# Two-layer hybrid decoder trunk: the compressed branch's first layer in plain fp32 over four groups of 32 columns, and the gate columns joined to the K and V block

### What does this kernel compute?

```python
proj = x @ w_in[i]                       # 1024 x (3*512 + 512 + 6*128 + 24)
(b_g, c_g, h, q, kc, vc, k_s, v_s, k_w, v_w, gates) = jnp.split(proj, split_points, axis=-1)

def _compress(a, pe, w1, b1, w2, b2):    # a: 2 groups x 256 tokens x 64; once for kc, once for vc
    ...                                  # 15 blocks of 32 tokens, stride 16, per group
    blocks = (blocks + pe).reshape(B, G, nc, CMP_LEN * dk)     # 30 rows of 2048
    return jax.nn.gelu(blocks @ w1 + b1) @ w2 + b2             # w1: 2048 x 256, w2: 256 x 64

g = jax.nn.sigmoid(gates.astype(jnp.float32))                  # 8 heads x 3 branches
out = g[..., 0:1] * unchunk(o_c) + g[..., 1:2] * unchunk(o_s) + g[..., 2:3] * unchunk(o_w)
```

### Which lines change?

The first layer of the compressed branch reads w1 from the raw buffers as plain fp32, and the blocks as plain fp32 too, with no high and low halves. Step k of 16 writes to partitions 32*(k%4) to 32*(k%4)+32 of the PSUM bank, so that four partial sums stand in four groups of 32 partitions (30 in use, two filled with zero blocks). The transposes of the hidden rows become matmuls with four stacked identities, which also add the four partial sums. TensorE itself now releases the raw buffers of units 7, 8, 10 and 11, and these units take no ring slots. The gate columns stand behind the 256 columns of the K and V block (280 in all), in the ring slot of unit 4 for k = 0 to 6 and in a small buffer for k = 7; the gates come out by token, so the exponential goes straight to `egate` and the two transposes go.

```diff
@@ -53,8 +53,12 @@
     return (L * NU + u) % RAWS
 
 
+def split_no(L, u):
+    return L * (NU - 4) + u - sum(w < u for w in W1_U[0] + W1_U[1])
+
+
 def slot_of(L, u):
-    return (L * NU + u) % SLOTS
+    return split_no(L, u) % SLOTS
 
 
 N_ATT = 13
...
@@ -81,6 +86,7 @@
         seen = (np.arange(NBLK)[None] * 16 + 31) <= (p + P * t)[:, None]
         c[:, C_MA + NBLK * t:C_MA + NBLK * (t + 1)] = np.where(seen, 0.0, MASKED)
         c[:, C_M01 + NBLK * t:C_M01 + NBLK * (t + 1)] = seen
+    c[:, C_Q:C_Q + NG * NBLK] = np.tile(np.eye(32), (4, 1))[:, 0:NG * NBLK]
     pos = p[:, None] // NBLK
     c[:, C_BM:C_BM + NH] = NPAIR * (pos % NG) + pos // NG == np.arange(NH)[None]
     c[:, C_BLK:C_BLK + 2] = (p[:, None] // HEAD == np.arange(2)[None]) / HEAD
...
@@ -168,8 +174,7 @@
         step_par = sb("step_par", [P, 2, 2, 2, 4])
         par = sb("par", [P, 56])
         gate_w = sb("gate_w", [P, KT, NGATE])
-        gate_wh = sb("gate_wh", [P, KT, NGATE], f32r)
-        gate_wl = sb("gate_wl", [P, KT, NGATE], f32r)
+        kw_last = sb("kw_last", [P, 2, 256 + NGATE], f32r)
 
         qkv = sb("qkv", [P, TT, 20 * HEAD])
         ln_par = qkv[:, :, :].rearrange("p t f -> p (t f)")[:, 0:2 * D_MODEL].rearrange("p (a f) -> p a f", a=2)
...
@@ -180,14 +185,12 @@
         ffn_y = work[:].rearrange("p (s v c n) -> p s v c n", s=2, v=2, c=2)
         w2 = sb("w2", [P, 2, 2, HEAD])
         b2 = sb("b2", [1, 2, HEAD])
-        egateT = sb("egateT", [NGATE, SEQ])
         egate = sb("egate", [P, TT, NGATE])
         kTh = sb("kTh", [P, 2, SEQ], f32r)
         kTl = sb("kTl", [P, 2, SEQ], f32r)
 
-        blocks = [part[:, :, :].rearrange("p t f -> p (t f)")[:, 480 * kv:480 * (kv + 1)]
-                  .rearrange("p (j b) -> p j b", j=NJ) for kv in range(2)]
-        hid = sb("hid", [NG * NBLK, CMP_HID])
+        blocks = [part[:, kv, :].rearrange("p (j b) -> p j b", j=NJ) for kv in range(2)]
+        hid = sb("hid", [P, CMP_HID])
         hx = sb("hx", [P, 2, 2 * NBLK])
         hu = sb("hu", [P, 2, 2 * NBLK])
         ht = sb("ht", [P, 2, 2 * NBLK])
...
@@ -292,11 +291,14 @@
             return (L * NU + u) // RAWS + 2 * i
 
         def slot_round(L, u, i=0):
-            return (L * NU + u) // SLOTS + i
+            return split_no(L, u) // SLOTS + i
 
         def unit_used(eng, L, u, i=0):
 
             eng.wait_ge(slot_free[slot_of(L, u)], CREDIT + slot_round(L, u, i) + 1)
+
+        def raw_used(eng, L, u):
+            eng.wait_ge(split_done[raw_of(L, u)], CREDIT + raw_round(L, u) + 1)
 
         def split_hi(act, L, u, i=0):
             act.wait_ge(raw_in[raw_of(L, u)], 16 * (raw_round(L, u, i) + 1))
...
@@ -304,9 +306,18 @@
             nc.scalar.activation(ring_hi[slot_of(L, u)][:], raw[raw_of(L, u)][:], ACT.Copy).then_inc(hi_done, 1)
 
         def split_lo(eng, L, u, i=0):
-            eng.wait_ge(hi_done, L * NU + u + 6 * i + 1)
+            eng.wait_ge(hi_done, split_no(L, u) + 6 * i + 1)
             eng.tensor_tensor(ring_lo[slot_of(L, u)][:], raw[raw_of(L, u)][:], ring_hi[slot_of(L, u)][:].bitcast(fp32),
                               ALU.subtract).then_inc(split_done[raw_of(L, u)], 1)
+
+        def kw_pieces(L):
+
+            slot, src = slot_of(L, 4), raw[raw_of(L, 4)][:].rearrange("p (k n) -> p k n", k=KT)
+            halves = [r[slot][:, 0:(KT - 1) * (256 + NGATE)].rearrange("p (k n) -> p k n", k=KT - 1) for r in (ring_hi, ring_lo)]
+            return [([h[:, :, 0:256] for h in halves], src[:, 0:KT - 1, :]),
+                    ([h[:, :, 256:] for h in halves], gate_w[:, 0:KT - 1, :]),
+                    ([kw_last[:, a, 0:256] for a in range(2)], src[:, KT - 1, :]),
+                    ([kw_last[:, a, 256:] for a in range(2)], gate_w[:, KT - 1, :])]
 
         def bcast(ap, axis, shape):
             return ap.unsqueeze(axis).to_broadcast(shape)
...
@@ -452,12 +463,21 @@
                                                bank[2 + t][:].rearrange("p (a b f) -> p b a f", a=2, b=2)[:, b], ACT.Copy)
                 ins.then_inc(qkv_copied, 1)
 
+            def split_kw_hi(L):
+                act.wait_ge(raw_in[raw_of(L, 4)], 16 * (raw_round(L, 4) + 1))
+                act.wait_ge(slot_free[slot_of(L, 4)], CREDIT + slot_round(L, 4))
+                act.wait_ge(gate_in, 16 * (L + 1))
+                for (hi, _), src in kw_pieces(L):
+                    ins = nc.scalar.activation(hi, src, ACT.Copy)
+                ins.then_inc(hi_done, 1)
+
             def copy_kw(L, t):
 
                 if t == 0:
-                    act.wait_ge(proj_done, 4 * L + 3)
+                    act.wait_ge(proj_done, 3 * L + 3)
                 else:
                     unit_used(act, L, 4)
+                nc.scalar.activation(egate[:, t, :], bank[4 + t][:, 256:256 + NGATE], ACT.Exp, scale=-1.0).then_inc(gates_in, 1)
                 nc.scalar.activation(kv_slots(t)[:, :, 2, :], bank[4 + t][:, 0:256].rearrange("p (b f) -> p b f", b=2),
                                      ACT.Copy).then_inc(qkv_copied, 1)
 
...
@@ -483,10 +503,10 @@
 
             def copy_hidden(L, kv):
 
-                unit_used(act, L, W1_U[kv][1])
+                raw_used(act, L, W1_U[kv][1])
                 if kv:
                     act.wait_ge(hidT_done, 2 * L + 1)
-                nc.scalar.activation(hid[:], bank[2 + kv][0:NG * NBLK, 0:CMP_HID], ACT.Copy).then_inc(hid_copied, 1)
+                nc.scalar.activation(hid[:], bank[2 + kv][:, 0:CMP_HID], ACT.Copy).then_inc(hid_copied, 1)
 
             def tanh(L, kv):
                 act.wait_ge(tanh_in, 2 * L + kv + 1)
...
@@ -611,21 +629,13 @@
                         ffn_par[:, :, v].rearrange("p s c k -> p k s c"),
                         bank[6][:, 0:176].rearrange("p (k v s c) -> p k v s c", k=4, v=2, c=2)[:, :, v], ACT.Copy)
                 nc.scalar.activation(par[:], bank[6][:, 176:232], ACT.Copy).then_inc(par_ready, 1)
-                split_hi(act, L, 8)
                 copy_kw(L, 0)
                 split_hi(act, L, 9)
                 copy_kw(L, 1)
-                act.wait_ge(proj_done, 4 * L + 4)
-                nc.scalar.activation(egateT[:], bank[7][0:NGATE, 0:SEQ], ACT.Exp, scale=-1.0).then_inc(gates_in, 1)
-                split_hi(act, L, 10)
                 copy_c(L, 0)
                 for b, (dst, src) in enumerate(((qTh[:, 0:2, :], bank[6]), (qTh[:, 2:4, :], bank[7]), (kTh[:], bank[0]))):
                     act.wait_ge(qkT_done, 4 * L + b + 1)
                     nc.scalar.activation(dst.rearrange("p i n -> p (i n)"), src[:], ACT.Copy).then_inc(qkT_hi, 1)
-                for kv in range(2):
-                    act.wait_ge(blocks_in, 2 * L + kv + 1)
-                    nc.scalar.activation(blocks_h[kv], blocks[kv], ACT.Copy).then_inc(blocks_hi, 1)
-                split_hi(act, L, 11)
                 conv_init(L, 0)
                 exps(L, 0)
                 copy_hidden(L, 0)
...
@@ -1036,10 +1046,11 @@
                     masks()
                 else:
                     x_low(L, XT_BANK, 1, xT_hi, xT_lo[1])
-                split_lo(V, L, 4)
-                dve.wait_ge(gate_hi, L + 1)
-                V.tensor_tensor(gate_wl[:], gate_w[:], gate_wh[:].bitcast(fp32), ALU.subtract).then_inc(gate_lo, 1)
-                for u in (5, 6, 7, 8):
+                dve.wait_ge(hi_done, split_no(L, 4) + 1)
+                for (hi, lo), src in kw_pieces(L):
+                    ins = V.tensor_tensor(lo, src, hi.bitcast(fp32), ALU.subtract)
+                ins.then_inc(split_done[raw_of(L, 4)], 1)
+                for u in (5, 6):
                     split_lo(V, L, u)
                 dve.wait_ge(par_ready, L + 1)
                 for t in range(TT):
...
@@ -1050,27 +1061,23 @@
                     dve.wait_ge(qkT_hi, 3 * L + b + 1)
                     V.tensor_tensor(dst.rearrange("p i n -> p (i n)"), src[:], hi.rearrange("p i n -> p (i n)").bitcast(fp32),
                                     ALU.subtract).then_inc(qkT_copied, 1)
+                V.memset(part.rearrange("p t (j b) -> p (t j) b", j=NJ)[:, :, NG * NBLK:32], 0.0)
                 dve.wait_ge(qkT_done, 4 * L + 4)
                 for kv in range(2):
                     tok = bank[1][:, 256 * kv:256 * (kv + 1)].rearrange("p (g c r) -> p r g c", g=NG, r=8)
                     for half in range(2):
                         pos = par[:, 24 + 16 * kv + 8 * half:32 + 16 * kv + 8 * half]
-                        ins = V.tensor_tensor(blocks[kv][:, 8 * half:8 * half + 8, :].rearrange("p r (g c) -> p r g c", g=NG),
+                        ins = V.tensor_tensor(blocks[kv][:, 8 * half:8 * half + 8, 0:NG * NBLK].rearrange("p r (g c) -> p r g c", g=NG),
                                               tok[:, :, :, half:half + NBLK],
                                               pos.unsqueeze(2).unsqueeze(3).to_broadcast([P, 8, NG, NBLK]), ALU.add)
                     ins.then_inc(blocks_in, 1)
-                for kv in range(2):
-                    dve.wait_ge(blocks_hi, 2 * L + kv + 1)
```

(66 more changed lines are left out.)

### What does the profiler show before the change?

The page is one execution under the profiler, slowest core; times in us unless marked ns, Lnnn a source line. Parts: engine busy times, 40 slices in busy tenths (PEclk is TensorE's granted clock), DMA queues, the critical chain, the costliest instruction groups (busy, mean ns, idle before and its releaser), DMA issues.

```text
span 699.5 us, 11208 instructions
## 1 busy us (share of the span) xinstructions
PE 682.2 (98%) x4310; PEld 601.3 (86%) x4310; DVE 519.2 (74%) x762; ACT 370.1 (53%) x556; POOL 95.4 (14%) x54
## 2 busy tenths in 40 slices
PE   8999999999999999999999999999999999999995
PEld 5899999888998888888778999987889888888884
DVE  4675768878897777777796467697859877777756
ACT  5664535413875666655346443553248566666630
POOL 0000020230361111110000000204105511111001
PEclk9999999899999999999999999999999999999999
DMA  9982443332865555555348243523357855555301
GB/s 291 316 266 63 138 164 121 121 120 78 286 235 190 198 199 198 204 201 174 103 132 285 66 126 119 180 64 118 121 187 242 294 181 180 181 180 180 120 0 60
DMA packets 87401, 116.81 MB, mean 167 GB/s; under 512 B 5230, under 2 KB 73536, under 8 KB 87360
## 3 DMA queue, kind: packets, MB, share of 16 engines
q1 hardware_dynamic: 85920, 111.85, 47.9%
q10 hardware_dynamic: 1440, 4.39, 1.8%
HBM read 115.19 MB, written 1.05 MB: 166 GB/s over the span
## 4 chain that ended last, share of the span: by engine, by line
PE 90%; DVE 6%; DMA 1%; issue 1%; POOL 1%; ACT 1%; SPq 0%; DVEq 0%; ACTq 0%; POOLq 0%
PE bank L1194 19%; PE bank L1196 18%; PE bank L1195 18%; PE bank L1454 17%; PE bank L1457 9%; PE bank L1279 3%; PE bank L1266 2%; DMA x_tok<-in_x 1%; PE bank L1215 1%; DVE ring_lo L308 1%; DVE x_tok L970 1%; DVE stats L954 1%; DVE x_tok L952 1%; PE bank L1258 1%; DVE x_tok L978 1%
## 5 line engine op out<-in xcount | busy, mean ns | idle before, releaser
L308 DVE TENSOR_TENSOR ring_lo<-raw,ring_hi 128x2048 fp32r<-128x2048 f32 x102 | 232.6, 2284 | 22.6 <-ACT ring_hi L304 22.3
L304 ACT ACTIVATE ring_hi<-raw 128x2048 fp32r<-128x2048 f32 x102 | 194.3, 1908 | 12.9 <-DMA raw<-in_w_in 9.4
L1454 PE MATMUL bank<-xx,ring_hi 128*128 128x512 f32 x512 | 127.8, 391 | 0.0
L1454 PEld LDWEIGHTS bank<-xx,ring_hi 128*128 128x128 f32 x512 | 93.1, 189 | 17.3
L721 POOL COPY step_par<-ffn_par 128x16 f32 (+1 forms) x22 | 64.3, 2927 | 219.4 <-DVE work L989 219.4
L1194 PE MATMUL bank<-xx,ring_hi 128*128 128x256 f32 x320 | 92.4, 289 | 0.0
L1195 PE MATMUL bank<-xx,ring_hi 128*128 128x256 f32 x320 | 90.5, 283 | 0.0
L1196 PE MATMUL bank<-xx,ring_lo 128*128 128x256 f32 x320 | 90.5, 283 | 0.0
L989 DVE SCALAR_TENSOR_TENSOR work<-conv_o,step_par,work 128x254 f32<-128x254 f32 (+1 forms) x128 | 56.2, 481 | 38.4 <-ACT work L560 37.3
L1194 PE MATMUL bank<-ring_hi,xx 128*128 128x512 f32 (+1 forms) x224 | 81.0, 361 | 3.8 <-DVE xx L783 3.8
L1194 PE MATMUL bank<-ring_hi,hTh 128*128 128x512 f32 (+1 forms) x224 | 80.7, 360 | 0.0
(11 more groups left out here) (186 smaller groups left out, 989.6 us busy)
## 6 DMA issues: line engine op xcount, KB each, us to landing
raw<-in_w_up SPq DMA_DIRECT2D x44, 1024.0 KB, 5.2
raw<-in_w_down SPq DMA_DIRECT2D x22, 1024.0 KB, 5.1
raw<-in_w_in SPq DMA_DIRECT2D x21, 1024.0 KB, 5.3
raw<-in_cmp_w SPq DMA_DIRECT2D x8, 1024.0 KB, 5.8
raw<-in_w_out SPq DMA_DIRECT2D x8, 1024.0 KB, 4.8
qkv<-in_ln_g ACTq DMA_DIRECT2D x4, 512.0 KB, 3.6
qkv<-in_ln_b ACTq DMA_DIRECT2D x4, 512.0 KB, 4.9
raw<-in_w_in SPq DMA_DIRECT2D x2, 512.0 KB, 5.0
```

The costliest lines, as they stand in the source:

```text
L304: nc.scalar.activation(ring_hi[slot_of(L, u)][:], raw[raw_of(L, u)][:], ACT.Copy).then_inc(hi_done, 1)
L308: eng.tensor_tensor(ring_lo[slot_of(L, u)][:], raw[raw_of(L, u)][:], ring_hi[slot_of(L, u)][:].bitcast(fp32), ALU.subtract).then_inc(split ...
L1454: pe.matmul(dst[:], wh[:, k, P * c:P * (c + 1)], xx[:, k].rearrange("p a n -> p (a n)"), start=k == 0, stop=False)
```

### What were the times without the change?

| | us |
|---|---|
| time, median of 3 runs | 707.14 (705.29 to 708.36) |
| the profiled execution, its own time | 701.97 |
| its span in the trace | 699.5 |
| TensorE (PE) busy | 682.2 (98%) |
| TensorE weight loads (PEld) busy | 601.3 (86%) |
| VectorE (DVE) busy | 519.2 (74%) |
| ScalarE (ACT) busy | 370.1 (53%) |
| GpSimd (POOL) busy | 95.4 (14%) |
| chain that ended last, share of PE | 90% |
| mean granted TensorE clock | 0.99 of full speed |

### What was predicted before the run?

The prediction took TensorE to bound the stretch and summed 707.1 us less 5.2 for the gates, less 8.7 for the first layer, plus 1 of waits, to 694 us. It predicted 693.5 us, range 684 to 703 us.

### What happened to the run time?

Slower: a run takes 0.79% more time than it did.

| | before | after |
|---|---|---|
| time, median of 20 runs | 704.51 us (701.52 to 708.36) | 709.10 us (707.21 to 714.47) |
| ratio to before | 1 | 1.0079 (95% interval 1.0059 to 1.0099) |
| the profiled execution, its own time | 701.97 us | 710.81 us |
| its span | 699.5 us | 709.0 us |
| PE busy | 682.2 us (98%) | 673.1 us (95%) |

The kernel became slower by 0.8%, about 5 us. All three engines have less to do; TensorE is busy for 9 us less in a span that is 9.5 us longer.

A forecast was written before the change was run, and what follows sets the result against it.

The forecast's parts named there:

- The bound: Stretch from 45 to 66 us: TensorE, busy for 98% of the span, sets the pace through its matmuls alone.
- The gates: K and V block: 24 matmuls and two transposes go, 24 columns come; saves 2.6 us a layer, 5.2 us in all.
- The overlap of the groups: Compressed branch's first layer: about two groups at work at a time, 3.6 us per product, 8.7 us saved over the kernel.
- The held buffers: Raw buffers held until TensorE has read them; units 10 and 11 load later, 1 us of waits in all.
- The sum: Whole kernel: 707.1 - 5.2 (gates) - 8.7 (first layer) + 1 (waits) = 694 us.
- The forecast of the other side: Slower, chance 0.06: groups one after another, 5.4 us more; late loads at three units per layer, 12 us; 719 us.

### Why was the prediction wrong?

**The main cause.** The kernel got slower because ScalarE copied V's hidden rows (the output of the compressed branch's first layer for V, which TensorE must turn next) only after it had split units 12, 13 and 14, three units of convolution weights, and those splits waited for loads that the change made late. TensorE stood still for 9.4 us in the first layer and 10.0 us in the second, between V's first layer and the copy. With only the copy and the tanh behind it put ahead of the splits of 13 and 14, the kernel took 694.73 us in place of 709.10 us. With unit 12's load also ahead of those of units 10 and 11 (V's first-layer weights), and one group of exponentials and the convolution's square ahead of the splits, it took 684.88 us, 2.4% less than before, with the buffers held just as long. The profile of the changed kernel has it in one line of TensorE's waits:

```profile
PE bank L1308 <- ACT hid L509: 19.5, 2, 10.0
```

**The bound: right for TensorE's own work.** The prediction said that TensorE bounds the stretch, so that matmuls taken away there shorten it. The trace of the changed kernel is 2.5 us ahead where the block tokens are turned, 6.2 us ahead at the start of V's first layer (66.09 against 72.28 us) and 9.95 us ahead at its end (68.0 against 77.95 us), as it would be if TensorE's work alone set the pace. The gain was real and was then lost in one place.

**The gates: right in mechanism and nearly in size.** Joining the gate columns to the K and V block was to save 2.6 us per layer, and the trace of the changed kernel shows 2.5 us in the first layer. The kernel before with only the gate columns joined took 698.35 us against 703.95 us for the kernel before, measured beside it (ratio 0.9886, interval 0.9843 to 0.9929).

**The overlap of the groups: mis-sized.** The prediction expected two groups at work at a time and 3.6 us per product, since each fp32 matmul leaves two records and the second was thought to wait for the first. No run shows such a limit at two. All four groups ran together: 1.86 us for the 32 records of a product, against 7.02 us when all were written to one group. (For four groups the prediction named 1.9 us; a quarter of its 7.1 us is 1.8 us.) The saving was 3.9 us per product, 15.6 us over the kernel's four products, where 8.7 us was put into the sum. The prediction had read the overlap off matmuls that used only two halves of the columns, and such a row can't tell two from four. The Trainium skill, page TensorE: Matmul & The Clock Gate, part 3 on packing small matmuls, says that matmuls with a narrow stationary operand can run concurrently when they are placed in different tiles of the array. The trace agrees, with 3.8 times for four groups of fp32.

**The held buffers: the step that failed.** The prediction saw that the raw buffers are now held until TensorE has read them and that units 10 and 11 are loaded late, priced one load at 5.8 us against some 9 us of other matmuls, and allowed 1 us of waits in all. For units 10 and 11 that came out right: the chain shows no wait ahead of V's first layer. In all it failed: the one wait at the hidden rows has 19.5 us. It missed three things.
- It followed the late loads only to the matmuls that read them. Units 12, 13 and 14 sit behind them: 12 in SyncE's queue of loads, 13 and 14 because they use the buffers of 10 and 11. TensorE needed none of them yet. In the first layer unit 12 was issued at 57.6 us, although its buffer had been free since 46 us, and 13 and 14 only from about 67 us.
- The copy of the hidden rows stood behind the splits of 12 to 14 in ScalarE's program, and the trace shows ScalarE idle for 2.57 and 1.07 us ahead of the last two splits while the rows were ready to be copied. Before, that order was free: the last of these splits ended at 77.24 us, and V's first layer ended only at 77.95 us. An order that costs nothing while every load is early became the path.
- 5.8 us is the median landing time of these weights in the kernel before, where units 10 and 11 were issued 3.8 us apart. Now three loads were issued within 1.4 us, and the third landed 10.2 us after its issue (57.6 to 67.8 us).

**The clock: not in the sum.** After the wait TensorE ran its 256-column matmuls at 0.21 us instead of 0.12 us until 85 us, at a granted clock of 0.50, which is 1.2 GHz. With 40 matmuls whose results are not used put into each wait, the clock stayed at 1.00, TensorE was 3.0 us earlier behind the first wait and 5.7 us earlier behind the second, both together, and the kernel took 705.11 us. So about 4 us of the 709.10 us by the medians are the low clock's, for which the sum had no term. The Trainium skill, page TensorE: Matmul & The Clock Gate, section HAM oscillation — how this bites in real kernels, describes how a wait for a load between bursts of matmuls lowers the clock for the next burst. The trace agrees: 1.00 ahead of the 9.4 us wait and 0.50 behind it.

**The balance of the first layer.** 9.95 us gained, 9.96 us from the end of V's product to the first turning matmul, 3.0 us for the low clock: the first attention round's product with V starts at 86.93 us against 83.92 us before, 3.0 us later. In the second layer the same happens again (432.46 against 426.62 us, 5.8 us later in all), near the 5.6 us that the ratio 1.0079 makes of 704.5 us. The profiled spans differ by 9.5 us. The other 3.7 us arise between 469 and 497 us, where the clock was at 0.50 from 478 to 490 us. That it made the whole 3.7 us is not shown. The kernel before had a shorter low stretch there (0.77 and 0.80 in the windows from 472 to 480 us), and the profiled runs of the gates alone and of the kernel with the added matmuls had one too, so it isn't a mark of this change. Why it is longer in some executions stays open.

**The sum, term by term.** It started from 707.1 us, the median of three runs, where twenty gave 704.51 us. It took off 13.9 us for gates and first layer, where the traces show 9.95 us at the end of V's first layer in layer one, which comes to some 19.9 us, an estimate, if the second layer gains as much. It added 1 us of waits, where 19.5 us were measured, and nothing for the low clock behind them.

**The forecast of the other side** named late loads and groups that run one after another, for 719 us. The second half of it was wrong, and the first was right in kind, 12 us against the 19.5 us measured, but put at the matmuls of the late units rather than at the copy on ScalarE.

### What carries over to other kernels?

When a change makes a load later, follow every in-order queue that waits for it, and look at what stands behind the wait there: the price is paid by the next instruction that TensorE needs, not by the one that uses the load. Loads that were early in the profile before show hardly a wait, so the order behind them has not been tested; write down for each queue what it would do if the load came 20 us later. And when a profile shows less work on every engine but a longer span, go first to the one wait line that is new.

### What did the runs show of the hardware?

- Plain fp32 matmuls with 128 x 32 stationary columns and 256 moving columns, written to four groups of 32 partitions in turn, overlap 3.8 times: 32 records in 1.86 us with four groups, 7.02 us with one. These sixteen matmuls took a third of the 5.8 us of the 48 fp32r matmuls that they replace.
- The granted clock went from 1.00 to 0.50 while TensorE stood still for 9.4 us and was back at 1.00 from 86 us; TensorE had started again at 77.96 us.
- Three loads of 1 MB issued within 1.4 us landed up to 10.2 us after their issue; the median for the 21 loads of that kind (`raw<-in_w_in`) in this kernel is 5.4 us.
